# Inputs laid out in the order of their transfers, and a single-expert step issued as one product of 128 columns

**Profile.** The page is one execution under the profiler, slowest core; times in us unless marked ns, Lnnn a source line. Parts: engine busy times, 40 slices in busy tenths (PEclk is TensorE's granted clock), DMA queues, the critical chain, the costliest instruction groups (busy, mean ns, idle before and its releaser), DMA issues.

```text
span 1796.4 us, 27288 instructions
## 1 busy us (share of the span) xinstructions
PE 1734.4 (97%) x10880; PEld 951.8 (53%) x10881; DVE 627.7 (35%) x1575; ACT 372.5 (21%) x659; POOL 0.3 (0%) x5
## 2 busy tenths in 40 slices
PE   8999999999999899999899999999999998999997
PEld 6555778855434444444375557787544443444442
DVE  4953422153422222222368444121544222222223
ACT  2022521021111111111220244100211111111111
POOL 0000000000000000000000000000000000000000
PEclk9999999999999999999999999999999999999999
DMA  8432263667999999999845233536579999999995
GB/s 275 166 133 102 96 214 113 244 250 269 397 418 417 419 419 418 418 417 414 322 158 181 100 119 116 188 141 257 234 280 396 418 418 418 418 419 417 411 418 203
DMA packets 121638, 522.37 MB, mean 291 GB/s; under 512 B 9572, under 2 KB 28132, under 8 KB 74024
## 3 DMA queue, kind: packets, MB, share of 16 engines
q1 hardware_dynamic: 121512, 520.60, 73.4%
HBM read 519.52 MB, written 1.05 MB: 290 GB/s over the span
## 4 chain that ended last, share of the span: by engine, by line
PE 87%; DMA 6%; DVE 3%; ACT 1%; SPq 1%; issue 1%; DVEq 0%; ACTq 0%
PE ps L1112 21%; PE ps L688 18%; PE ps L696 15%; PE ps L1121 11%; PE ps L1091 6%; PE ps L1157 6%; DMA arena<-in_moe_w_dram 3%; DMA arena<-in_w_in_dram 2%; DMA x<-in_moe_w_dram 1%; PE ps L1070 1%; PE ps L1036 1%; PE ps L990 1%; PE ps L1138 1%; PE ps L822 1%; PE ps L834 1%
## 5 line engine op out<-in xcount | busy, mean ns | idle before, releaser
L1112 PE MATMUL ps<-arena,wide 128*32 128x512 f32 x2592 | 408.6, 592 | 0.0
L688 PE MATMUL ps<-wide,arena 128*128 128x256 f32 x1152 | 258.4, 385 | 6.9 <-DMA arena<-in_w_in_dram 5.5
L688 PEld LDWEIGHTS ps<-wide,arena 128*128 128x128 f32 x1152 | 220.4, 193 | 38.9 <-issue 4.1
L1121 PE MATMUL ps<-arena,PT 128*32 128x512 f32 x1296 | 225.1, 609 | 13.5 <-DMA arena<-in_moe_w_dram 12.4
L1112 PEld LDWEIGHTS ps<-arena,wide 128*32 128x32 f32 x2592 | 114.9, 110 | 199.6 <-issue 199.4
L1960 DVE SCALAR_TENSOR_TENSOR y_slots<-ps,slot_gate,y_slots 128x512 fp32r<-128x512 f32 x118 | 88.6, 751 | 267.9 <-ACT y_slots L1447 267.9
L696 PE MATMUL ps<-arena,wide 128*128 128x512 f32 (+1 forms) x384 | 155.6, 561 | 0.0
L1112 PE MATMUL ps<-norm,wide 128*32 128x512 f32 x608 | 154.8, 592 | 0.0
L1447 ACT ACTIVATE y_slots<-ps,slot_gate 128x512 fp32r<-128x512 f32 x118 | 81.3, 689 | 311.7 <-PE ps L1121 311.7
L1157 PE MATMUL ps<-y_slots,pickT 128*128 128x512 f32 x472 | 139.6, 417 | 4.6 <-DVE y_slots L1960 4.6
L1112 PE MATMUL ps<-wide 128*32 128x512 f32 x640 | 140.7, 592 | 0.0
(11 more groups left out here) (277 smaller groups left out, 1671.9 us busy)
## 6 DMA issues: line engine op xcount, KB each, us to landing
arena<-in_moe_w_dram SPq DMA_DIRECT2D x258, 1024.0 KB, 14.3
norm<-in_moe_w_dram SPq DMA_DIRECT2D x44, 1024.0 KB, 13.4
wide<-in_moe_w_dram SPq DMA_DIRECT2D x40, 1024.0 KB, 12.0
arena<-in_w_in_dram SPq DMA_DIRECT2D x16, 2048.0 KB, 8.1
third<-in_w_in_dram SPq DMA_DIRECT2D x12, 2048.0 KB, 8.9
x<-in_moe_w_dram SPq DMA_DIRECT2D x22, 1024.0 KB, 19.3
half_slot<-in_moe_w_dram SPq DMA_DIRECT2D x40, 512.0 KB, 16.9
arena<-in_w_in_dram SPq DMA_DIRECT2D x8, 1024.0 KB, 10.0
```

The source lines that it names most:

```text
L688: last = pe.matmul(out[:, i * T:(i + 1) * T], w[:, k, c * P:(c + 1) * P], act[:, k, :], start=(k == 0), stop=(k == kc - 1))
L1112: last = pe.matmul(ps[i * SEAT:(i + 1) * SEAT, 6, :], xg[:, p // BATCH % 2, k, s:s + SEAT], w13[:, k, :, :], start=(k == 0), stop=(k == KD ...
L1121: last = pe.matmul(ps[rows, bank, :], hT[:, p % 2, j, rows], w_down[v % E_SLOTS][j][:, h * BANK:(h + 1) * BANK], start=(j == 0), stop=(j = ...
```

**Timings so far.**

| what | value |
|---|---|
| median of 3 runs | 1800.11 us (1798.38 to 1800.13) |
| profiled execution: its own time / span of the trace | 1798.22 us / 1796.4 us |
| TensorE (PE) busy | 1734.4 us (97%) |
| chain that ended last | PE 87%; DMA 6%; DVE 3%; ACT 1% |
| TensorE idle until weights of the experts landed, both layers | 13.6 us (arena, 5 times) and 1.1 us (x, once) |
| TensorE idle until w_in landed | 5.5 us, 3 times, longest 2.4 us |
| parameter turns of layer 0 (L731, L735) in the chain | 0.36 and 0.18 us |
| DMA moved, packets | 522.37 MB, 121638 |
| up weights of an expert: transfers, time to landing | 2 of 1024 KB; 12 to 14 us |

**Computes.**

```python
def hybrid_mixer(x, ...):
    z = x @ w_in                                   # 1024 x 7704
    ...                                            # y_conv, y_ret, y_nsa from columns of z
    m = gm[:, :, 0] * y_conv + gm[:, :, 1] * y_ret + gm[:, :, 2] * y_nsa
    return m @ w_out

def moe(x, router_w, router_b, w1, w3, w2, ws1, ws3, ws2):
    ...                                            # gates: top 8 of 64 experts for each token
    h = jax.nn.silu(jnp.einsum("nd,edf->nef", xb, w1)) * jnp.einsum("nd,edf->nef", xb, w3)
    y = jnp.einsum("nef,efd->nd", h * gb[..., None], w2)       # w1, w3: 1024 x 256, w2: 256 x 1024
    shared = (jax.nn.silu(xt @ ws1) * (xt @ ws3)) @ ws2
```

**Change tried.** The host lays the inputs out anew. The blocks of w_in lie one after the other, each with all that goes to one partition side by side; first and third expert weights lie side by side, so that one transfer of 2 MB brings 16 KB to each partition where two of 1 MB brought 8 KB each; a turned copy of x is loaded straight to xT in layer 0, and x itself later; the convolution's rows and the position rows are turned on the host. The steps with three experts move from 4 and 10 to 3 and 12, and the single-expert step from 26 to 27; the single-expert step is issued as one product of 128 columns in place of four of 32.

```diff
+W_IN_BLOCKS = {**{f"ab{h}": [(z + h * 2 * P, 2 * P) for z in (Z_CA, Z_CB)] for h in range(2)},
+               **{n: [block] for n, block in NATURAL.items()},
+               **{f"g{b}{h}": [(Z_MG + b * D + h * BANK, BANK)] for b in range(3) for h in range(2)}}
...
-STEPS = expert_steps(30, (4, 10, 25, 28, 29), 26)
+STEPS = expert_steps(30, (3, 12, 25, 28, 29), 27)
...
-            sp.dma_start(consts[:, 0:P], a["consts"][:, 0:P]).then_inc(boot, 16)
-            sp.dma_start(x[:, :, :], a["x"].rearrange("b (t p) d -> p (b t) d", p=P)).then_inc(boot, 16)
+            sp.dma_start(xT, a["x_turned"]).then_inc(boot, 16)
 
             def load_consts():
+                sp.dma_start(consts[:, 0:P], a["consts"][:, 0:P]).then_inc(ident_loaded, 16)
...
-                    if name in ("ab0", "ab1"):
-                        w = slot.rearrange("p (k i n) -> p k i n", k=KD, i=2)
-                        for i, first in enumerate((Z_CA, Z_CB)):
-                            c = first + int(name[2]) * 2 * P
-                            sp.dma_start(w[:, :, i, :], w_in[l, :, :, c:c + 2 * P]).then_inc(done, 8 + 8)
-                        return
...
-                sp.dma_start(chan_raw[0:TAPS, :], a["conv_dw"][l]).then_inc(chan_loaded, 16)
-                for i, n in enumerate(("conv_db", "conv_ln_g", "conv_ln_b")):
-                    sp.dma_start(chan_raw[TAPS + i:TAPS + i + 1, :], a[n][l:l + 1, :]).then_inc(chan_loaded, 16)
-                for i, v in enumerate("kv"):
-                    sp.dma_start(pe_raw[:, i, :], a[f"nsa_pe_{v}"][l]).then_inc(pe_loaded, 16)
                 load("ab1")
                 if l > 0:
                     sp.wait_ge(scattered, 1)
                     sp.sem_inc(left_experts, 1)
+                sp.dma_start(chan, a["conv_rows"][l]).then_inc(chan_loaded, 16)
+                sp.dma_start(peT, a["nsa_pe"][l]).then_inc(pe_loaded, 16)
                 load("nq")
+                if l == 0:
+                    sp.dma_start(x[:, :, :], a["x"].rearrange("b (t p) d -> p (b t) d", p=P)).then_inc(x_loaded, 16)
...
-                def load_up(v, s, w1=None, w3=None):
-                    for i, w in enumerate((w1, w3) if w1 is not None else (moe_w1[l, v - 1], moe_w3[l, v - 1])):
-                        sp.dma_start(w_up[s][:, i, :, :], w).then_inc(up_loaded[s], 16)
+                def load_up(v, s, w13=None):
+                    sp.dma_start(up_homes[s], w13 if w13 is not None else moe_w13[l, v - 1]).then_inc(up_loaded[s], 16)
...
-            pe.wait_ge(boot, 32)
+            pe.wait_ge(boot, 16)
             for l in range(L):
                 enter_layer(pe, l)
-                for t in range(TT):
-                    pe.wait_ge(x_ready, l * TT + (t + 1))
-                    pe.sem_inc(entered, 1)
-                    turn_tokens(x, t).then_inc(x_turned, 1)
-                pe.wait_ge(xT_act, 1)
-                pe.wait_ge(xT_dve, 1)
-
-                conv_inputs(0)
-                pe.wait_ge(chan_loaded, 64)
-                for k in range(KC):
-                    pe.transpose(ps[:, 2, k * CHAN_ROWS:(k + 1) * CHAN_ROWS], chan_raw[:, k * P:(k + 1) * P],
-                                 ident[0:CHAN_ROWS, 0:CHAN_ROWS])
-                pe.wait_ge(pe_loaded, 32)
-                for v in range(2):
-                    last = pe.transpose(ps[0:DH, 3, v * CB:(v + 1) * CB], pe_raw[:, v, :], ident[0:CB, 0:CB])
-                last.then_inc(params_turned, 1)
-                for c in range(1, KC):
+                if l > 0:
+                    for t in range(TT):
+                        pe.wait_ge(x_ready, l * TT + (t + 1))
+                        pe.sem_inc(entered, 1)
+                        turn_tokens(x, t).then_inc(x_turned, 1)
+                    pe.wait_ge(xT_act, 1)
+                    pe.wait_ge(xT_dve, 1)
+
+                for c in range(KC):
                     conv_inputs(c)
...
+                def tiles_of(p):
+
+                    if len(set(SEAT_LOAD[p])) == 1:
+                        return [(slice(0, P), SEAT_LOAD[p][0])]
+                    return [(slice(i * SEAT, (i + 1) * SEAT), v) for i, v in enumerate(SEAT_LOAD[p])]
+
                 def step_up(p):
 
                     for k in range(KD):
-                        for i, v in enumerate(SEAT_LOAD[p]):
+                        for rows, v in tiles_of(p):
                             w13 = w_up[v % E_SLOTS].rearrange("p w k f -> p k w f")
-                            s = p % BATCH * P + i * SEAT
-                            last = pe.matmul(ps[i * SEAT:(i + 1) * SEAT, 6, :], xg[:, p // BATCH % 2, k, s:s + SEAT],
+                            s = p % BATCH * P
+                            last = pe.matmul(ps[rows, 6, :], xg[:, p // BATCH % 2, k, s + rows.start:s + rows.stop],
                                              w13[:, k, :, :], start=(k == 0), stop=(k == KD - 1))
                     last.then_inc(pair_up, 1)
...
+    laid["x_turned"] = inputs["x"].reshape(T, P, KD).transpose(1, 2, 0)
+    rows = [inputs["conv_dw"]] + [inputs[n][:, None, :] for n in ("conv_db", "conv_ln_g", "conv_ln_b")]
+    laid["conv_rows"] = _np.concatenate(rows, 1).reshape(L, CHAN_ROWS, KC, P).transpose(0, 3, 2, 1)
+    laid["nsa_pe"] = _np.stack([inputs["nsa_pe_k"], inputs["nsa_pe_v"]], 1).transpose(0, 3, 1, 2)
+    w_in = inputs["w_in"].reshape(L, P, KD, D_IN)
+    for name, blocks in W_IN_BLOCKS.items():
+        laid[f"w_{name}"] = _np.concatenate([w_in[..., z:z + n] for z, n in blocks], -1).reshape(L, P, -1)
+    for kind in ("moe", "shared"):
+        w1, w3 = [inputs[f"{kind}_{n}"] for n in ("w1", "w3")]
+        parts = [w.reshape(w.shape[:-2] + (P, KD * FE)) for w in (w1, w3)]
+        laid[f"{kind}_w13"] = _np.concatenate(parts, -1)
```

More of the change, by code:

```diff
@@ L233, in build @@
         chan = tail(P, KC * CHAN_ROWS).rearrange("p (k r) -> p k r", k=KC)
-        chan_raw = E[0:CHAN_ROWS, 1, 0:CH]
-        pe_raw = E[0:CB, 1, CH:CH + 2 * DH].rearrange("p (v d) -> p v d", v=2)
         peT = tail(DH, 2 * CB).rearrange("p (v c) -> p v c", v=2)
@@ L304, in build @@
         boot_dma = sem("boot_dma")
+        x_loaded, ident_loaded = sem("x_loaded"), sem("ident_loaded")
         boot_step = sem("boot_step")
@@ L328, in build @@
         angles_ready, sin_ready = lsem("angles_ready"), lsem("sin_ready")
-        params_turned, params_ready = lsem("params_turned"), lsem("params_ready")
         conv_tap = lsem("conv_tap")
@@ L396, in build @@
         assert expert_numbers == list(range(expert_numbers[0], expert_numbers[-1] + 1))
-        w_in = a["w_in"].rearrange("l (p k) n -> l p k n", k=KD)
-        moe_w1 = a["moe_w1"].rearrange("l e (p k) f -> l e p k f", k=KD)
-        moe_w3 = a["moe_w3"].rearrange("l e (p k) f -> l e p k f", k=KD)
+        moe_w13, shared_w13 = a["moe_w13"], a["shared_w13"]
         moe_w2 = a["moe_w2"].rearrange("l e (p j) n -> l e p j n", j=2)
@@ L422, in slot_of, with round_loads @@
             return 2 * m + b
-        def up_loads(p, m):
-            return 16 * p + (32 * (SLOT_LOADS + 1) - 16 * (PAIRS + m))
-        def down_loads(p, m):
+        def round_loads(p, m):
             return 8 * p + (16 * (SLOT_LOADS + 1) - 8 * (PAIRS + m))
@@ L437, in up_ready @@
         def up_ready(eng, v):
-            eng.wait_ge(up_loaded[v % E_SLOTS], 32 * (v // E_SLOTS + 1))
+            eng.wait_ge(up_loaded[v % E_SLOTS], 16 * (v // E_SLOTS + 1))
         def down_ready(eng, v):
@@ L492, in _ @@
                 sources = {}
[L493 to L499, removed]
+                for name, blocks in W_IN_BLOCKS.items():
+                    cols = sum(n for _, n in blocks)
+                    sources[name] = (a[f"w_{name}"].rearrange("l p (k n) -> l p k n", k=KD)[l], cols)
                 for name, w in (("conv_pw", "conv_w_pw"), ("nsa_o", "nsa_w_o")):
@@ L571, in next_up @@
                 def next_up(v):
-                    e = expert_of(v)
-                    load_up(None, v % E_SLOTS, moe_w1[l, e], moe_w3[l, e])
+                    load_up(None, v % E_SLOTS, moe_w13[l, expert_of(v)])
                 def next_down(v):
@@ L583, in _ @@
                 sp.wait_ge(cmp_turned, 1)
-                load_up(0, 0, a["shared_w1"].rearrange("l (p k) f -> l p k f", k=KD)[l],
-                        a["shared_w3"].rearrange("l (p k) f -> l p k f", k=KD)[l])
+                load_up(0, 0, shared_w13[l])
                 load_up(1, 1)
@@ L625, in load_more @@
                     for b in range(2):
-                        load_up(None, slot_of(m, b), moe_w1[l, experts[b]], moe_w3[l, experts[b]])
+                        load_up(None, slot_of(m, b), moe_w13[l, experts[b]])
                     sp.wait_ge(pair_used, p)
@@ L671, in load_ready @@
                 n = at[name]
-                pe.wait_ge(ring_loaded[n % RING], sum(32 if m in ("ab0", "ab1") else 16 for m in LOADS[n % RING:n + 1:RING]))
+                pe.wait_ge(ring_loaded[n % RING], 16 * len(LOADS[n % RING:n + 1:RING]))
             def bank_of(kind, j):
@@ L744, in _ @@
```

(42 more changed lines are left out.)

**After the run.** Change in run time: -0.36%.

The changed kernel takes 1792.39 us (median of 6 runs, 1790.67 to 1795.41) where the kernel before took 1799.35 us in the same session (6 runs, 1797.38 to 1805.12). The ratio is 0.9964 with a 95% interval of 0.9947 to 0.998: 7.0 us less, of which the interval leaves between 3.6 and 9.5.

What follows compares the result with a forecast made beforehand. In the expert stage TensorE and DMA were taken as almost equally loaded, with transfers deciding. Gains of 2.5 (experts) + 1 (start) + 0.5 (parameter turns) + 1 (w_in waits) = 5 us gave 1795 us, range 1787 to 1803.

Steps and rivals of the forecast that it cites:

- Experts: Expert stages: 16 KB packets bring weights 4 us earlier, step 26 costs 3; with smoother loading 2.5 us for both layers.
- The start: Start: x and first w_in block land near 10.5 instead of 12.3 us; products lose more to slow clock; 1 us gained.
- Shorter waits in the mixers and the parameter turns of layer 1: Outside experts and start: 1 us from shorter waits for w_in, 0.5 us from parameter turns in the other layer.
- The single product: Single-expert step: saves nothing, as four tiles of 32 run side by side, x64 in 6.87 us like x16 of full width.
- The other side: 16 KB packets no faster than 8 KB, step 26 waits 3 us per layer, cold start eats its gain: 1804 us; slower 0.14.

**Why the prediction was right, and which of its steps were not.**

The forecast was 1795 us, in a range of 1787 to 1803, and faster by over 0.2% as the likeliest case; the changed kernel takes 1792.39 us, 7.0 us less than before. The direction was right, and so was the mechanism in the experts. But the gain comes mostly from elsewhere than the forecast said, so that the total came near by terms that were not well divided: the forecast had 2.5 us from the experts and 2.5 us from all the rest, and the rest alone measured 8.6.

**The main cause is the new layouts outside the experts.** With the first and third expert weights loaded in two transfers of 1 MB again, with rows of 8 KB, and with the step table of before, so that only the new layouts of w_in, x and the parameter rows and the single product are left, the kernel measured 1792.06 us, ratio 0.995 (0.9933 to 0.9966): the whole gain. The single product is not what gives it, since the changed kernel without it kept a ratio of 0.9955.

Where the time went is only partly placed. The end of the first 128 products moves from 43.4 us (mean of three kernels with the old start) to 41.2 (mean of the six with the new one), 2.2 us, and each of the six lies below each of the three. The mixer of layer 1 takes 380.7 us (mean of eight) against 382.5 (mean of three), 1.8 us; the experts 1.5 us; the turn between the layers 0.3; the mixer of layer 0 takes 379.4 us in both. That is 5.8 of the 7.0 us, but except for the start these differences are no larger than those between traces of one group (the experts took 901.4 to 904.9 us in the six traces with short rows and the old table). The granted clock holds a part of the gain. Its mean over an execution was 0.9911 in 49 executions of the kernel before and 0.9920 in 25 of the five kernels that have the new w_in and either long rows or the old table; their difference times the span, an estimate, is 1.5 us of the 8.0 us between the mean times of the two groups. The trace of the kernel before is also one of its faster executions (1798.22 us, where the 49 average 1800.1), so it cannot show the rest.

How the gain divides among the layouts is only partly resolved: the parameter rows alone on the kernel before gave 0.9984 (0.9975 to 0.9994), w_in put back left 0.9962 and x turned on the chip 0.9957, with intervals that overlap.

**Experts, counted as 2.5 us for both layers: right in mechanism, with a net gain too small to be seen in the medians.** The forecast took 422 GB/s for the longer rows from the cost of a packet at 1 and 8 KB, with the down weights still at 8 KB; the profile after shows 423 where before showed 418. That it is the row length was tested: one transfer of 2 MB with rows of 8 KB ran at 419 GB/s and took 1798.25 us. The Trainium skill's page "DMA: Bandwidth & Descriptors", section "Why small descriptors are slow (HBM only)", gives about 3 cycles of overhead for each packet beside one cycle for 32 bytes; an estimate from it is 0.6% for going from 8 to 16 KB. These traces show 1.2% although the down weights keep their shorter rows, and between 640 and 800 us the median packet of 16 KB took 614 ns and that of 8 KB 313, so two of them 626, which is 1.9%: about three times the estimate, and the measurement decides. The forecast then let the new table take 3 us per layer back at step 26, where one more expert is needed. With the short rows and the new table both expert stages took 909.8 us (mean of two traces) against 902.8 (mean of six with short rows and the old table): 3.5 us per layer, where 3 were forecast. With the long rows and the new table they took 901.3 (mean of two), so the long rows give 4.2 us per layer there, where 4 were forecast, and the net gain is 1.5 us. That is within the scatter of the six traces (901.4 to 904.9 us). In the medians it does not show: 1792.39 us with both changes in the experts, 1792.06 with neither. The place of the loss was not as forecast either. With the short rows and the new table the weights of step 26 landed at 843.29 us in layer 0, not at 845.5, and TensorE waited 1.7 and 1.9 us for them, not 3; the rest was lost behind the three-expert steps 3 and 12. The wait at step 26 in the changed kernel is 1.3 us in layer 0:

```profile
820.73 18.73 DMA arena<-in_moe_w_dram
839.46 0.14 issue
839.60 1.92 PE ps L1099 x16
841.52 7.06 PE ps L1091 x16
```

The last line is the single-expert step 27, 32.07 us behind step 25 where two steps take 30.73 when nothing waits. With the old table and the long rows the kernel measured 1790.92 us, ratio 0.9943 against 0.9964, a difference inside the intervals; its expert stages took 900.1 us, so that with the old table the long rows give 1.4 us per layer.

**The start, counted as 1 us: the step that failed.** The landing of the first weights was right (10.64 us, forecast 10.5). The forecast then said that the products would lose more to the slow clock without the turns of x ahead of them. They did not: the first 128 products took 30.56 us after and 30.99 before, and over all traces 29.75 to 30.78 us in the seven without turns of x, 29.75 to 30.99 in the four with them. So the earlier landing was kept, and the end of these products moved by 2.2 us, of which 0.54 are the parameter turns of layer 0, and not by 1. With w_in in the old layout the first products began at 11.77 us and ended at 42.28, which gives its longer rows about 1.1 us. With x turned on the chip again they began at 11.54 instead of 10.69 us and ended at 41.30 instead of 41.34. The two ends are the same because the products took 29.76 instead of 30.65 us, and a kernel without any turns took 29.75 too. That turns shorten the slow clock is therefore not shown, nor is what the host's turn of x is worth.

**Shorter waits in the mixers and the parameter turns of layer 1, counted as 1.5 us: too small, by an amount that stays open.** All that is left of the change outside the experts, the start included, was counted as 2.5 us and measured 8.6 us (ratio 0.995, from 6.1 to 12.1 us by its interval). The start accounts for 2.2 us of that; the traces place about 2 us in the turn between the layers and the mixer of layer 1. In the mixer of layer 1 TensorE waits for a block of gate weights, for 2.3 to 2.5 us in the three traces that have w_in and the start of before, and for 1.4 to 2.2 in the others. The wait shrinks by some tenths only. The larger price is what follows it. Here is the kernel before, in the window 1130 to 1150 us (busy time of each engine, granted clock, DMA share, GB/s), then the kernel with only the parameter rows changed:

```profile
1130.00:1150.00 20.00, 16.97 (x133) 12.91 (x132) 2.33 (x3) 2.22 (x4) 0.00 (x0) 0.91 0.87 315
```

```profile
1130.00:1150.00 20.00, 17.08 (x142) 13.31 (x141) 2.40 (x4) 1.93 (x3) 0.00 (x0) 1.00 0.82 295
```

The clock fell behind this wait in three of eleven traces (the kernel before, the kernel before with the single product, and the changed kernel itself), and 32 products then took 8.86 us instead of 7.17: 1.7 us beyond the wait itself. The 1.8 us between the means of the mixer come mostly from how many traces of each group hold such a fall. Two of the three had waited longest (2.4 and 2.5 us), the third 2.2; others with 2.0 to 2.3 us kept the clock. That shorter waits make the fall rarer fits these eleven, and is not shown by so few.

**The single product, counted as nothing: as good as right.** In the step of one expert, 16 products of 128 columns take 7.06 us where 64 of 32 columns take 6.87. With the old table the two intervals behind it are 15.27 and 15.16 us instead of 15.37, as its down products take 1.72 to 1.76 instead of 1.85 us a half and the gather beside them 1.91 instead of 2.11: 0.3 us per layer. With the new table it is 0.1. Alone on the kernel before it gave a ratio of 0.999 (0.998 to 1.0); taken away from the changed kernel, 0.9955 instead of 0.9964. The Trainium skill's page "TensorEngine Tiling (Array Packing)", section "Key Properties", says that a change of the tiling mode drains TensorE; the 0.1 to 0.2 us that the first up products on either side of the change take beyond 6.87 agree with that.

**The other side.** The rival said that rows of 16 KB might move no faster, which with the new table would give 1804 us. The condition was not met. Where rows of 8 KB were put back, with the up weights in two transfers and the new table, the kernel took 1799.7 us, ratio 0.9998: the gain was gone. Nothing more was lost, since the layouts outside the experts gave more than the rival allowed.

**What to carry to other kernels.**

- Try the parts of a change without its most promising part. Here the two changes in the experts, taken out, left the whole gain.
- Where the transfers and the matmul engine are equally loaded, judge a schedule of uses by prefix: count the bytes issued ahead of the last weight that a step needs, and compare their landing with the step's own time. A table tuned to one transfer rate costs at another: the same new table cost 7 us over both expert stages at 418 GB/s, and about 1 us at 423.
- A shorter start is to be read from the end of its first large group of products, over several traces, and not from their beginning. Here the products began 0.85 us earlier without the turns of x and ended at the same time, and their own length differed by 1.2 us between executions.
- When a median moves by 7 us and two traces by 3, compare stages over several traces before looking for a cause: here the first 128 products of layer 1 alone took from 27.86 to 30.84 us.

**What the runs showed of the hardware.**

The turn between the layers leaves TensorE on the lower of its two clock levels (1.2 instead of 2.4 GHz) for a time that differs between executions. The chain of the kernel before, 32 and 96 products of layer 1, then that of the kernel after, the same 128:

```profile
904.11 7.14 PE ps L688 x32
911.25 0.36 PE ps L731 x4
911.62 0.18 PE ps L735 x2
911.79 20.92 PE ps L688 x96
```

```profile
901.07 30.79 PE ps L669 x128
```

The first is at full speed but for its beginning (28.06 us for 128), the second lost 2.7 us, though the instructions of TensorE between the last up product and these products are the same 81. The granted clock was 0.50 for 6.8 us in the first trace (up to 902.4 us, before these products) and for 13.7 us in the second (up to 907.0 us, well into them). Over eleven traces the 128 products took 27.86 to 30.84 us.

Expert weights with the up weights in packets of 16 KB moved 1.2% faster than with all of them in packets of 8 KB or less (423 against 418 GB/s). Merging two transfers into one while keeping packets of 8 KB gave 419 against 418 GB/s, and times of 1798.25 and 1799.7 us that their intervals do not tell apart.
